# Bias table from one row per head, the gate's mix in the transposes' bank, weight loads in parts, and another order at three seams

**Profile.** How to read it: one execution, slowest core, us unless ns; L and a number is a source line. 1 busy time by engine, 2 the same in 40 slices (tenths; PEclk the granted TensorE clock), 3 DMA queues, 4 the chain that set the end, 5 groups by cost and what they waited for, 6 DMA issues and landing times.

```text
span 1869.2 us, 39958 instructions; the slowest of 8 cores (1846.5 to 1869.2 us)
## 1 busy us (share of the span) xinstructions
PE 1542.5 (83%) x13480; PEld 906.4 (48%) x13480; DVE 917.5 (49%) x1891; ACT 899.6 (48%) x1850; POOL 587.5 (31%) x800
## 2 busy tenths in 40 slices
PE   3356888599999878899999855799999899999963
PEld 2233555366666545566666545344444444444421
DVE  1054565355554566656555431145364553636545
ACT  0133445366767544566676641336355353544532
POOL 2064455344443554554544360001001010011010
PEclk9678999799999999999999967899999899999986
DMA  8926112721212121122121044545545464554531
GB/s 152 172 39 89 60 35 77 136 69 36 69 35 69 35 69 54 50 69 69 35 69 36 35 117 81 122 118 154 138 133 156 122 175 118 144 158 134 142 117 60
DMA packets 130546, 175.02 MB, mean 94 GB/s; under 512 B 35118, under 2 KB 95198, under 8 KB 130346
## 3 DMA queue, kind: packets, MB, share of 16 engines
q1 hardware_dynamic: 107306, 133.45, 24.8%
q0 software_dynamic: 23040, 39.01, 11.2%
HBM read 133.71 MB, written 60.79 MB: 104 GB/s over the span
## 4 chain that ended last, share of the span: by engine, by line
PE 55%; DVE 11%; DMA 9%; issue 9%; POOL 6%; ACT 6%; SPq 2%; DVEq 1%; ACTq 0%; POOLq 0%
PE pS L781 6%; PE pA L769 6%; PE pS L769 6%; PE pB L769 6%; PE pO L743 4%; PE pB L648 4%; PE pA L648 4%; PE pM L812 4%; DMA vo<-T 3%; PE pT L812 3%; PE pA L755 3%; PE pS L722 2%; PE pB L665 2%; ACT PT L889 2%; PE pA L665 2%
## 5 line engine op out<-in xcount | busy, mean ns | idle before, releaser
L889 ACT ACTIVATE PT<-pS 128x512 bf16<-128x512 f32 (+2 forms) x390 | 214.2, 573 | 108.3 <-PE pS L722 107.9
L648 PE MATMUL pB<-w,xnT 128*128 128x512 bf16 x760 | 179.9, 379 | 4.5 <-ACT T L871 4.4
L755 PE MATMUL pA<-wo,oT 128*128 128x512 bf16 x512 | 125.0, 388 | 61.7 <-DVE SGA L1031 44.0
L743 PE MATMUL pO<-VA,PT 128*128 128x130 bf16 x2176 | 148.4, 223 | 11.2 <-DVE T L1085 7.5
L1327 POOL TENSOR_SCALAR stt<-stt 128x1 f32<-128x1 f32 (+1 forms) x33 | 6.2, 187 | 451.4 <-ACT junk L952 451.4
L889 ACT ACTIVATE PT<-pM 128x512 bf16<-128x512 f32 (+1 forms) x194 | 111.5, 575 | 74.2 <-PE pM L722 74.1
L743 PEld LDWEIGHTS pO<-VA,PT 128*128 128x128 bf16 x2176 | 137.4, 100 | 15.3 <-issue 11.7
L781 PE MATMUL pS<-U,cw 128*32 128x512 bf16 (+3 forms) x2560 | 127.2, 340 | 20.2 <-DMA U<-u_scr 20.2
L722 PE MATMUL pS<-qT,KT 128*128 128x256 bf16 x726 | 133.8, 278 | 8.2 <-ACT PT L889 8.0
L648 PE MATMUL pA<-w,xnT 128*128 128x512 bf16 x520 | 124.3, 382 | 3.9 <-DVE xg L1101 1.8
L921 ACT ACTIVATE SG<-pS 128x512 bf16<-128x512 f32 (+2 forms) x72 | 39.5, 548 | 164.0 <-PE pS L769 158.1
(11 more groups left out here) (196 smaller groups left out, 3148.4 us busy)
## 6 DMA issues: line engine op xcount, KB each, us to landing
U<-u_scr SPq DMA_DIRECT2D x224, 135.0 KB, 3.1
x_scr<-xg SPq DMA_DIRECT2D x33, 512.0 KB, 2.6
x1n<-x_scr SPq DMA_DIRECT2D x33, 512.0 KB, 5.0
xg<-x SPq DMA_DIRECT2D x32, 512.0 KB, 3.7
xt<-x_scr POOLq DMA_DIRECT2D x32, 512.0 KB, 6.5
y<-xt SPq DMA_DIRECT2D x32, 512.0 KB, 4.0
ko<-T SPq DMA_DIRECT2D x32, 256.0 KB, 4.1
vo<-T SPq DMA_DIRECT2D x32, 256.0 KB, 4.2
```

What stands on the lines that cost most here:

```text
L648: mm = pe.matmul(bank[b][:, :], input_of(piece[1])[:, dt, :], w0[:, j, dt, :], start=dt == 0, stop=dt == 7)
L743: mm = pe.matmul(bank[b][0:w, c * 130 : (c + 1) * 130], PT[:, p, k, o : o + w], values[:, key_slot(n, j), x, :], start=q == 0 and k == 0 a ...
L755: mm = pe.matmul(bank[b][:, :], oT[:, et, :], wo0[:, x, et, :], start=et == 0, stop=et == 7)
L889: act.activation(out=PT[:, p % NPT, k, 0:e], in_=bank[b][:, 0:e], func=AF.Exp, scale=0.125).then_inc(out[b], 1)
```

**Starting point.**

- median of 3 times: 1877.96 us (1870.24 to 1991.5)
- profiled execution: its own time / span of the slowest core: 1870.77 / 1869.2 us
- busy over the span: PE, DVE, ACT, POOL: 83%, 49%, 48%, 31%
- chain that ended last: PE, DVE, DMA, issue, POOL, ACT: 55%, 11%, 9%, 9%, 6%, 6%
- PE busy in 0 to 140 us / granted clock: 59.34 us / 0.80
- PE busy in 187 to 234 us / granted clock: 39.14 us of 47 / 1.00
- PE busy in 328 to 375 us / granted clock / DMA share: 27.61 us of 47 / 0.78 / 0.73
- PE busy in 1000 to 1050 us / granted clock: 47.38 us of 50 / 1.00
- PE busy in 1050 to 1100 us / granted clock: 32.80 us of 50 / 0.83
- PE busy in 1845 to 1870 us / granted clock: 12.71 us of 25 / 0.83

**Computes.**

```python
z = einsum(rmsnorm(x), w_in)              # q, k, v, g_a, u_b, v_b, g_b: 7 x 512 columns
s = q.k * d**-0.5 + bias[bucket(k - q)]   # both maps; masked by chunks of 64
o = (softmax(s1) - lam * softmax(s2)) @ v
out_a = rmsnorm(o) * 0.8 * silu(g_a)
out_b = gelu(u_b) * (tril(w_s) @ layernorm(gelu(v_b)) + b_s) * silu(g_b)
x1 = x + concat(out_a, out_b) @ w_out     # layer 0; k, v are outputs too
u = a * sigmoid(b)                        # layer 1: a, b, g = rmsnorm(x1) @ w_in1
c = silu(layernorm(conv31(u))) * silu(g)
y = rmsnorm(x1 + c @ w_out1)
```

**Change tried.** Six parts, told without what they are for:

1. **Bias table.** One matmul makes a 4x384 row table (was four, each 128x384). It goes to a DRAM scratch of 6 KB (was 768 KB), is read back in two loads as shifted rows, and is turned by a matmul with a flip matrix. The loads are issued right after the table, in the piece SETB (were in SETN, later in SyncE's order).
2. **K and V of tile 1** are evicted to two other slots of T, without the wait for the stores of tile 0.
3. **G4** writes the transposes' bank pT, and G3 moves ahead of the first half of O.
4. **Loads in parts.** The sample's cache goes as eight parts over tiles 0 to 2, the first weights of layer 1 as six parts over tiles 7 to 12, the last weights as four parts.
5. **Last tile of layer 0.** The loads N1L and the first N1 come first in the list; OT, G4, O and the convolution weights CW are put between them.
6. **End of layer 1.** CV, ST and the statistics of the last group come before the output projections TL of the group before, which are then dealt out among the last P2A, P2C, P2B. The tables of Sqrt and Silu are called for ahead. TF is cut in TF (square, rstd) and TFb (scaling and store), one tile later.

Besides, POST (per head) and FINb (per tile) use other DVE instructions.

```diff
 # work_order, beside tile n
-            beside.extend([("G2c", n + 1, 0), ("G1b", n + 1, 0)])
+            beside.extend([("G3", n + 1, 0), ("G2c", n + 1, 0), ("G1b", n + 1, 0)])
         if n > 0:
             beside.append(("O", n - 1, 0))
-            beside.extend([("G2d", n + 1, 0), ("G3", n + 1, 0)])
+            beside.append(("G2d", n + 1, 0))
...
-            beside.append(("CACHE", 0, 0))
+            beside.append(("VONES", 0, 0))
+        if n < SAMPLE - 1:
+            beside.extend(("CACHE", n, k) for k in range(3) if 3 * n + k < 8)
-        if n == SAMPLE + 3:
-            beside.append(("W1", 0, 0))
+        if SAMPLE + 3 <= n < SAMPLE + 9:
+            beside.append(("W1", n - SAMPLE - 3, 0))
         if n == NT - 1:
+            beside = [("PREP", 0, 0), ("N1L", 0, 0), ("N1L", 0, 1), ("POST", n - 1, 3), ("FIN", n - 1, 0), ("FINb", n - 1, 0)]
+            beside.extend([("CW", 0, 0), ("N1", 0, 0), ("N1L", 1, 0), ("N1", 0, 1), ("N1L", 1, 1), ("OT", n - 1, 0), ("G4", n, 0), ("G4b", n, 0)])
+            beside.extend([("NB", 0, 0), ("W1B", 0, 0), ("CW", 0, 1), ("N1", 1, 0), ("N1L", 1, 2), ("NB", 0, 1), ("O", n - 1, 0), ("CW", 0, 2), ("N1", 1, 1)])
...
 # end of work_order: e is the last group, p the one before
+    out.extend([("CV", e, 5), ("ST", e, 4), ("P2C", p, 7), ("P2B", p, 6), ("P2B", p, 7), ("CV", e, 6), ("ST", e, 5), ("XT", p, 1), ("XT", p, 2), ("CV", e, 7), ("ST", e, 6)])
+    tails = [("TL", p, (i, j)) for i in range(len(tiles_of(p))) for j in range(2)]
+    tail(tails)
+    out.extend([("ST", e, 7), ("P2S", e, 0)])
...
+    for m, piece in enumerate(chain):      # chain: P2A, P2C, P2B of e
+        out.append(piece)
+        if m % 3 == 2:
+            tail(tails)
 # banks
-        if kind in ("A0b", "OT", "NB"):
+        if kind in ("A0b", "OT", "NB", "G4"):
             use(piece, "pT")
 # ScalarE, K and V
-                if n == 1:
-                    at.wait_ge(k_kept if kind == "K" else v_kept, 16)
-                    at.wait_ge(k_bf if kind == "K" else v_bf, 1)
-                else:
+                if n > 1:
                     at.wait_ge(zu_ready, n)
-                act.activation(out=T[:, 0 if kind == "K" else 1, :], ...
+                act.activation(out=T[:, kv_slot(kind, n), :], ...
 # SyncE, SETB and SETN
-                for h in range(4):
-                    for k, first in enumerate((127, 255)):
-                        sp.dma_start(out=near[:, 2 * h + k, :], in_=bass.AP(gd_d, h * 128 * 384 + first, [[383, 128], [1, 128]])).then_inc(near_in, 16)
+                for k in range(2):
+                    sp.dma_start(out=near[:, k, :, :], in_=bass.AP(gd_d, 128 * k, [[1, 128], [384, 4], [1, 128]])).then_inc(near_in, 16)
 # GpSimd, W1 and CACHE
-                for s in (1, 0, 2):
-                    pool.dma_start(out=runs(w1a[:, s, :, :]), in_=w1av[s]).then_inc(w1a_in[s], 16)
+                s, part = (1, 0, 2)[n // 2], slice(3 * (n % 2), 3 * (n % 2) + 3)
+                pool.dma_start(out=runs(w1a[:, s, :, :])[:, part, :], in_=w1av[s, :, part, :]).then_inc(w1a_in[s], 16)
+                p = 3 * n + x
+                if p < 4:
+                    pool.dma_start(out=KS[:, p, 0:SEQ], in_=ktv[:, p, :]).then_inc(ck_in[p % 2], 16)
+                else:
+                    pool.dma_start(out=VS[:, 0:16, p - 4, 0:128], in_=cv_d.ap()[:, p - 4, :, :]).then_inc(cv_in[p - 4], 16)
```

More of the change, by code:

```diff
@@ L208, in work_order @@
     out.extend([("POST", last, 3), ("FIN", last, 0)])
-    closing = {0: [("ONES", 0, 0)], 1: [("FINb", last, 0)], 3: [("OT", last, 0)], 4: [("O", last, 0), ("O", last, 1), ("WO1", 0, 0)], 6: [("PASS2", 0, 0)]}
+    closing = {0: [("ONES", 0, 0)], 1: [("FINb", last, 0)], 3: [("OT", last, 0)], 4: [("O", last, 0), ("O", last, 1), ("WO1", 0, 0)], 6: [("PASS2", 0, 0), ("WO1", 1, 0)], 8: [("WO1", 2, 0)], 9: [("WO1", 3, 0)]}
     late = {
[1 row of a table removed]
[1 row of a table added]
         5: [("P2A", 2), ("P2C", 1), ("P2B", 0), ("P2A", 3), ("P2C", 2), ("P2B", 1)],
@@ L220, in work_order, with tail @@
     steps = [(g, c) for g in range(NG) for c in range(8)]
-    for s in range(len(steps) + 18):
-        g, c = s // 8, s % 8
+    scaled_later = []
+    def tail(tails):
+        if tails:
+            out.append(tails.pop(0))
+            _, g, (i, j) = out[-1]
+            if j == 0 and scaled_later:
+                out.append(scaled_later.pop(0))
+            if j == 1:
+                out.append(("TF", g, i))
+                scaled_later.append(("TFb", g, i))
+    for s, (g, c) in enumerate(steps):
         norms, tails = [], []
@@ L235, in work_order @@
                         norms.append((kind, gg, x))
[L237 to L242, removed]
         half = len(norms) if c == 0 else (len(norms) + 1) // 2
-        if s < len(steps):
-            out.extend([("PB", g, c), ("PA", g, c)])
+        out.extend([("PB", g, c), ("PA", g, c)])
         out.extend(closing.get(s, []))
@@ L250, in work_order @@
         if c != 7:
[L251 to L260, removed]
+            tail(tails)
+        out.append(("PG", g, c))
+        if 0 < g < NG - 1:
+            if 4 <= c < 4 + len(tiles_of(g + 1)):
+                out.append(("NB", g + 1, c - 4))
+            if 2 <= c < 2 + len(tiles_of(g + 1)):
+                out.append(("N1", g + 1, c - 2))
+            if c < len(tiles_of(g + 1)):
+                out.append(("N1L", g + 1, c))
         out.extend(norms[half:])
-        tail()
-        if 3 <= s < len(steps) + 3:
+        tail(tails)
+        if s >= 3:
             out.append(("CV", *steps[s - 3]))
-        if 4 <= s < len(steps) + 4:
+        if s >= 4:
             out.append(("ST", *steps[s - 4]))
@@ L269, in work_order @@
         while tails:
-            tail()
-        if c == 7 and s < len(steps) and ends_sequence(g):
+            tail(tails)
+        if c == 7 and ends_sequence(g) and g < NG - 1:
             out.extend([("TRU", g, 0), ("TRU", g, 1)])
+    e, p = NG - 1, NG - 2
+    out.extend([("CV", e, 5), ("ST", e, 4), ("P2C", p, 7), ("P2B", p, 6), ("P2B", p, 7), ("CV", e, 6), ("ST", e, 5), ("XT", p, 1), ("XT", p, 2), ("CV", e, 7), ("ST", e, 6)])
+    tails = [("TL", p, (i, j)) for i in range(len(tiles_of(p))) for j in range(2)]
+    tail(tails)
+    out.extend([("ST", e, 7), ("P2S", e, 0)])
+    tail(tails)
+    out.extend([("TRU", e, 0), ("XT", p, 3), ("TRU", e, 1)])
+    tail(tails)
+    out.append(("P2R", e, 0))
+    chain = []
+    for x in range(10):
+        chain.extend([(k, e, x - back) for k, back in (("P2A", 0), ("P2C", 1), ("P2B", 2)) if 0 <= x - back < 8])
+    for m, piece in enumerate(chain):
+        out.append(piece)
+        if m % 3 == 2:
+            tail(tails)
+        if m in (8, 14):
+            out.append(("XT", e, (m - 8) // 6))
+    while tails:
+        tail(tails)
+    out.extend([("XT", e, 2), ("XT", e, 3)])
+    tails = [("TL", e, (i, j)) for i in range(len(tiles_of(e))) for j in range(2)]
+    while tails:
+        tail(tails)
+    out.extend(scaled_later)
     return out
@@ L320, in count_uses @@
         elif kind == "SETB":
-            for h, b in enumerate(("pS0", "pS1", "pM", "pO1")):
-                use((*piece, h), b)
+            use(piece, "pO1")
         elif kind == "SETW":
             use(piece, "pO0")
+        elif kind == "SETN":
+            for k, b in enumerate(("pS0", "pS1")):
+                use((*piece, k), b)
         elif kind == "QK":
@@ L439, in build_program @@
     rbt, rb15, rb8 = sbs("rbt", [32, 4]), sbs("rb15", [32, 4]), sbs("rb8", [32, 4])
-    oh, lhb = sbs("oh", [32, 384]), sbs("lhb", [32, 4, 128])
-    gds, near = sbs("gds", [128, 4, 384]), sbs("near", [128, 8, 128])
+    oh = sbs("oh", [32, 384])
+    gds, near = sbs("gds", [4, 384]), sbs("near", [128, 2, 4, 128])
     maskp, masks, tri = sbs("maskp", [128, 128]), sbs("masks", [128, NSAMPLE]), sbs("tri", [128, 128])
     wst, lamt = sbs("wst", [128, 4, 128]), sbs("lamt", [128, 4, 64])
-    scf, idf = sbs("scf", [128, 8, 30]), sbs("idf", [128, 128])
+    scf, idf, flip = sbs("scf", [128, 8, 30]), sbs("idf", [128, 128]), sbs("flip", [128, 128])
+    flipb = setup.enter_context(nc.sbuf_tensor("flipb", [128, 128], BF16))
+    nearb = setup.enter_context(nc.sbuf_tensor("nearb", [128, 2, 4, 128], BF16))
     scb = setup.enter_context(nc.sbuf_tensor("scb", [128, 8, 31], BF16))
@@ L557, in build_program @@
     q_zero = sem("q_zero")
-    rb_diff, bias_lhs, bias_ready = (sem(n) for n in ("rb_diff", "bias_lhs", "bias_ready"))
+    bias_prep, bias_ready = sem("bias_prep"), sem("bias_ready")
     scales, lam_prod, lam_exp, lam_ready = (sem(n) for n in ("scales", "lam_prod", "lam_exp", "lam_ready"))
@@ L622, in step_of, with columns @@
         return 8 * g + c
+    def columns(g, part):
+        return slice(0, tokens_of(g))
     def piece_before(kind, g, c, back):
@@ L626, in piece_before, with kv_slot @@
         return (kind, s // 8, s % 8) if s >= 0 else None
+    def kv_slot(kind, n):
```

(113 more changed lines are left out.)

57 lines of the change are left out of this document (28 added, 29 removed), and 2 rows, old and new, of the table late.

**After the run.** Run time went up by 0.8%.

The changed kernel takes 1889.82 us where the kernel before takes 1873.34 us (medians of six runs each). The ratio is 1.008, with a 95% interval of 1.0054 to 1.0106; it leaves out the executions in which one die ran at a lower clock, one of the six before and two of the six after.

The account below looks back on a forecast made before the run. TensorE was taken to bound the kernel, so its idle places count. Six gains sum to 98 us; less a tenth for overlaps, 88 from about 1872 gives 1784 us, range 1752 to 1822.

Parts of the forecast that it names:

- the 32 us for layer 0: Layer-0 tiles: a full G3 covers O's 44.0 us of gate waits; some returns as other waits, leaving 32 us gained.
- The way to the other side: ScalarE held at G3 delays exponentials some 4 us a tile, 128 us over 32 tiles, near 1910 us; slower: chance 0.02.
- Start: Kernel start: waits for K and V stores vanish for tile 1, bias reload starts earlier, layer-0 weights' load remains; 15 us gained.
- Cache in parts: During the cache load PE is busy 29.4 us in 47, against 39.1 in the next 47; 10 us gained.
- Layer-1 weights in parts: One burst of layer-1 weights holds a V store 17 us and PE 16.4 us; six parts hide that, 16 us gained.
- Seam: Between the layers, PE waits for reloaded rows one after another; starting loads ahead of O hides about half, 16 us gained.
- End: Last 25 us, behind the last normalization: outputs dealt into it fill PE but add to DVE; 9 us gained.
- The middle of layer 1 stays: Middle of layer 1: no change in its time was expected, so no gain or loss was counted.

**Why the prediction was wrong.**

Forecast were 1784 us and a change for the better; the kernel became 0.8% slower, 1889.8 us against 1873.3.

**The main cause is G3's place in the list**, ahead of the layer norm G2c and of the first half of O. With G3 alone put back, the kernel takes 1834.9 us (ratio 0.9794 to the kernel before): 55 us less than the changed kernel. With G4 alone put back into the projections' banks it stays at 1890.2 us.

**The step that failed is the 32 us for layer 0.** It read 31 waits of TensorE for a bank, 44.0 us in all, as time to be had, because a full projection would cover them. The wait did go. But in the short tiles, those near the start of a prompt stream, TensorE's waits are not what sets the period, the time from one tile to the next. A loop through four engines does: K and V on TensorE, the gates on ScalarE and GpSimd, G4b (the reading of G4's result) on VectorE, its product on GpSimd, the layer norm, the transposed rows, and K of the next tile. TensorE has slack in this loop, and taking away one of its waits moves the slack elsewhere. With G4 out of the rotation and G3 back, O still waits 58.9 us, now for its residual adds, and the short tiles 18 to 24 take 27.2 us as they did before (27.3 us).

**What G3's move did to the loop.** G3's tanh may write its slot only after GpSimd has multiplied what G4b left there. In one such tile of the slowest core ScalarE stood 4.0 us for that, and VectorE, with G3's product ahead of the layer norm in its order, 1.9 us. From GpSimd's product to the next K it became 10.2 us instead of 8.9. TensorE, its G3 and O done early, gathered its slack into one wait of 4.0 us before K. After it K ran 3.57 us instead of 1.95, and V 2.66 us instead of 1.83: the granted clock was 0.50 in K, which is 1.2 GHz, where with G3 back it was 1.00. Over the seven passes of the loop from tile 17 to tile 24, on all cores, a pass takes 30.3 us against 27.2 us with G3 back; 2.1 of these 3.1 us lie in K and V, 1.0 us lies ahead of K, and nothing in the rest. With matmuls on constants put into the wait, K took 1.95 us again and a pass 28.9 us; the 0.7 us that stayed in K and V is a wait of V for its bank. So the lower clock holds two thirds of the loss there, and 1.4 us of it came back without moving G3. That run as a whole took 1886.3 us, no clear gain.
The Trainium skill ("TensorE: Matmul & The Clock Gate", section "HAM oscillation — how this bites in real kernels") describes a matmul loop that waits for a DMA in every pass and starts every next pass cold. The trace agrees for 37% of the K and Q projections from 660 to 910 us, and for none before; but the wait here is for VectorE's rows, not for a DMA.

**The way to the other side was named, but not its path.** ScalarE held at G3 was given as the strongest path to a slower kernel, near 1910 us, through delayed exponentials, at a chance of 0.02 for slower by over 2%. The hold came much as priced: 116.8 us in 31 waits on one core, where 128 us were forecast. But what it cost is not what it lasted. Of the 50.7 us by which the span is longer than with G3 back, 36.3 lie in the short tiles 2 to 7 and 17 to 24. In tiles 18 to 24 TensorE waited 0.3 us in all for exponentials (mean of the cores); there the hold reached the period through VectorE's product for G3 and the layer norm behind it. In the tiles with more keys the exponentials were delayed as feared, but cost little: in tiles 26 to 30 TensorE waited 11.9 us for them against 1.8 with G3 back, and a tile took 31.4 us against 30.9. When G4b's result was put elsewhere, so that the tanh was not held, the kernel took 1858.3 us: the hold is worth 31.5 of the 55 us. Of the 1.8 us that a pass from tile 17 to tile 24 then still lost, 1.5 lie in K and V, with K at the lower clock in 40 of 56 passes. The run that put back VectorE's order alone gave no price for it, because it made a new wait, on a bank (1923.2 us). That the time came out so near the kernel before is chance: a loss of 55 us and gains of some 36 us happened to be of like size.

**The other terms**, by the run with G3 put back, whose span is 36.3 us under the one before. They are read by their place in the time; no run undid one of them alone.

- Start, 15 us forecast: tile 0 ended 17.5 us earlier. Right: the weights' load, 49 us of the chain, is what remains.
- Cache in parts, 10 us forecast: tile 1 gained 9.8 us, but tiles 2 to 7 lost 6.1 us. About 4 us.
- Layer-1 weights in parts, 16 us forecast: tile 8 gained 14.6 us, tiles 9 to 15 lost 15.4 us. Nothing. "In six parts that hides" was wrong: ScalarE waited 17.3 us for the stores of V instead of 18.5 us, in five waits instead of two.
- Seam, 16 us forecast: 11.1 us.
- End, 9 us forecast: from the last projection PG to the end of the core 79.3 us instead of 88.4 (medians of the eight cores), 9.1 us. Right.
- "The middle of layer 1 stays" was wrong: from the end of tile 32 to that projection it took 657.7 us instead of 650.9, 6.8 us more. Why is open.

So even without G3's move the sum would have been 36 us, not 88: the 32 us of layer 0 were not there, the loads in parts gained almost nothing, the seam was sized too large, and the middle of layer 1 lost what had been put at nothing.

**What to carry to other kernels.**

Before a wait is counted as a gain, find the loop that sets the period: follow one pass of the chain of waits from an instruction to the same instruction of the next tile, and ask whether the wait lies on it. In a list that all engines walk in order, a piece moved earlier for TensorE also moves its followers on the other engines, where a shared buffer may not be free yet. A long load cut in parts gained nothing here: each part held up the small stores of its tile a little, where the whole load had held up one tile a lot. Ask whether each part's tile has slack.

**What the runs showed of the hardware.**

- TensorE's idle time costs differently by where it lies. Where TensorE stood 4.0 us before K (mean of 56 passes from tile 17 to tile 24), 50 of the 56 K projections took over 3 us; where it stood 1.0 us there, in the kernel before, they took 1.95 us and none over 3.
- A store of 512 KB that usually lands 2.6 us after its issue took 8.0 us (median) in the tiles that each loaded a part of the layer-1 weights (768 KB each, with G3 back).
